# Expert rows ordered once by a one-hot matmul, and half of the down projection in plain fp32

**Profile.** One profiled execution on the slowest core, in us unless ns is written; L12 is line 12 of the kernel. 1 busy time (PEld: TensorE's weight loads), 2 busy tenths in 40 slices (PEclk: granted clock), 3 DMA queues, 4 the chain that ended last, 5 costly groups with the idle time before them and its releaser, 6 DMA issues.

```text
span 1725.8 us, 25912 instructions
## 1 busy us (share of the span) xinstructions
PE 1543.4 (89%) x7790; PEld 1197.2 (69%) x7790; DVE 1339.2 (78%) x1601; ACT 1249.2 (72%) x1652; POOL 238.9 (14%) x120
## 2 busy tenths in 40 slices
PE   6999999998996899999999999989999999999982
PEld 5999999965785666666666666666666666666651
DVE  3544664432645799999999999999999999999985
ACT  4433633333444799988999899989998999899982
POOL 3000000000200011221121211221122112211210
PEclk9999999965897999999999999999999999999996
DMA  9866565411343699999999999999999999999974
GB/s 219 208 174 170 147 171 147 147 49 49 132 171 113 226 356 364 370 371 357 363 363 373 366 357 364 373 361 355 372 372 365 360 368 374 363 360 352 378 275 147
DMA packets 271095, 487.79 MB, mean 283 GB/s; under 512 B 14080, under 2 KB 112432, under 8 KB 253376
## 3 DMA queue, kind: packets, MB, share of 16 engines
q1 hardware_dynamic: 267424, 478.52, 80.0%
q0 software_dynamic: 3632, 8.76, 1.8%
HBM read 480.94 MB, written 18.87 MB: 290 GB/s over the span
## 4 chain that ended last, share of the span: by engine, by line
PE 59%; DVE 15%; issue 13%; ACT 10%; DMA 1%; DVEq 1%; ACTq 0%; SPq 0%; POOLq 0%
PE bank L1649 12%; PE bank L1650 10%; DVE lo L352 10%; PE bank L1381 6%; PE bank L1383 5%; PE bank L1382 5%; ACT hi L344 4%; PE bank L1628 4%; PE bank L1639 3%; ACT ylo L775 2%; PE bank L1682 2%; PE bank L1574 2%; PE bank L1575 2%; PE bank L1576 2%; DVE gsum L1249 1%
## 5 line engine op out<-in xcount | busy, mean ns | idle before, releaser
L352 DVE TENSOR_TENSOR lo<-raw,hi 128x1024 fp32r<-128x1024 f32 x898 | 1050.2, 1216 | 240.6 <-ACT hi L344 236.4
L344 ACT CAST hi<-raw 128x1024 fp32r<-128x1024 f32 x898 | 903.3, 1051 | 233.8 <-PE bank L1383 172.7
L1649 PE MATMUL bank<-hi,xs 128*128 128x512 f32 x1024 | 417.4, 408 | 32.2 <-DVE lo L352 32.2
L1650 PE MATMUL bank<-lo,xs 128*128 128x512 f32 x1024 | 404.4, 395 | 0.0
L1649 PE MATMUL bank<-hi,hs 128*128 128x512 f32 x512 | 230.0, 449 | 38.4 <-DVE lo L352 37.3
L1649 PEld LDWEIGHTS bank<-hi,xs 128*128 128x128 f32 x1024 | 192.1, 188 | 100.2 <-DVE lo L352 57.4
L1381 PE MATMUL bank<-uh,hi 128*128 128x272 f32 (+1 forms) x784 | 227.6, 290 | 5.7 <-DVE lo L352 2.9
L1383 PE MATMUL bank<-uh,lo 128*128 128x272 f32 (+1 forms) x784 | 226.1, 288 | 0.0
L1382 PE MATMUL bank<-ul,hi 128*128 128x272 f32 (+1 forms) x784 | 226.0, 288 | 0.0
L1650 PEld LDWEIGHTS bank<-lo,xs 128*128 128x128 f32 x1024 | 192.8, 188 | 40.1
L1650 PE MATMUL bank<-lo,hs 128*128 128x512 f32 x512 | 203.0, 397 | 0.0
(11 more groups left out here) (280 smaller groups left out, 1414.0 us busy)
## 6 DMA issues: line engine op xcount, KB each, us to landing
raw<-in_w_exp_gate_dram SPq DMA_DIRECT2D x128, 1024.0 KB, 7.8
raw<-in_w_exp_up_dram SPq DMA_DIRECT2D x128, 1024.0 KB, 7.2
raw<-in_w_exp_down_dram SPq DMA_DIRECT2D x128, 1024.0 KB, 6.9
raw<-in_w_in_dram SPq DMA_DIRECT2D x48, 1024.0 KB, 6.1
raw<-in_w_out_dram SPq DMA_DIRECT2D x16, 1024.0 KB, 5.0
yk<-expert_rows SPq DMA_DIRECT2D x8, 512.0 KB, 8.1
resid<-in_x_dram SPq DMA_DIRECT2D x1, 2048.0 KB, 9.0
resid<-in_x_dram POOLq DMA_DIRECT2D x1, 2048.0 KB, 8.1
```

Of the source, the lines that this page charges most:

```text
L344: act.copy(hi[g % SPLIT][:, :], raw[slot(c)][:, s * HALF:(s + 1) * HALF]).then_inc(hi_ready, 1)
L352: dve.tensor_tensor(lo[g % SPLIT][:, :], raw[slot(c)][:, s * HALF:(s + 1) * HALF], hi[g % SPLIT][:, :].bitcast(F32), ALU.subtract).then_in ...
L1649: pe.matmul(o[:, :], k, part(hi[g % SPLIT], i % 2, 512), start=first(i), stop=False)
L1650: ins = pe.matmul(o[:, :], k, part(lo[g % SPLIT], i % 2, 512), start=False, stop=last(i))
```

**Starting point.**

- time, median of 3 runs: 1723.77 us (1722.65 to 1726.69)
- span of the profiled execution: 1725.8 us
- PE busy: 1543.4 us (89%), 7790 matmuls
- DVE busy: 1339.2 us (78%)
- ACT busy: 1249.2 us (72%)
- DMA: 487.79 MB, mean 283 GB/s, 271095 packets
- of them under 2 KB, under 8 KB: 112432, 253376
- L352 `lo`, DVE: 898 instructions, 1050.2 us
- L344 `hi`, ACT: 898 instructions, 903.3 us

**Task.**

```python
def hier_moe(u, w_rg, b_rg, w_re, b_re, w_g, w_u, w_d):
    # u: 256 tokens x 2048; top-1 group, top-2 experts in it: combine (tokens, 4, 8)
    ...
    y = jnp.zeros((B * L, D), f32)
    for g in range(N_GROUPS):
        hg = jax.nn.silu(jnp.einsum('nd,edf->nef', xt, w_g[g])) * jnp.einsum('nd,edf->nef', xt, w_u[g])
        y = y + jnp.einsum('nef,efd->nd', hg * combine[:, g, :, None].astype(hg.dtype), w_d[g])
```

**Change tried.**

- The 512 pairs of token and expert get a place in expert order (`seat`). A one-hot matrix of 256 x 512 is multiplied once with the high and the low part of the rows, which gives all rows, transposed and in expert order, in `xall`. For an expert, ScalarE and VectorE cut its 64 columns out of `xall` at an offset read from `window` and split them into `xs`.
- In a step down of e-1 comes behind gate and up of e.
- Of down's four units two are split as before, but into three products with 64 stationary columns (high x high, low x high, high x low). The other two are multiplied in fp32 straight from `raw`, without `hi` and `lo`.
- The results need no addition of two halves: ScalarE copies them.
- Gate and up are loaded with four neighbouring rows per partition, 8 KB in one run, instead of four runs of 2 KB.

```diff
+        xall = u2_area("xall", [P, KD, 2 * SEQ + SLOTS])
...
-                    load_unit(sp, w[e, q * 512:(q + 1) * 512, :].rearrange("(k p) n -> p k n", p=P), c + q, m)
+            def rows_of(w, e, q):
+                return w[e, q * 512:(q + 1) * 512, :].rearrange("(p k) n -> p k n", k=4)
...
+                        if j in (4, 5):
+                            sp.wait_ge(native_used, 2 * (n - 2) + j - 3)
+                        else:
+                            sp.wait_ge(lo_ready, (step_unit(j + 6, n - 1) if j < 6 else step_unit(j - 6, n)).h + 2)
+                        load_step(e, j, n)
... ScalarE
+            for k in range(0, KD, 2):
+                act.wait_ge(xall_mm, k + 1)
+                ins = act.copy(xall[:, k, 0:2 * SEQ], bank[2 + k % 4][:, :])
+                ins.then_inc(xall_a, 1)
...
+            def result(n):
+
+                act.wait_ge(native_used, 2 * n + 2)
+                act.wait_ge(idx_ready, n + 1)
                 for q in range(4):
-                    act.copy(ylo[:, 512 * q:512 * (q + 1)], bank[2 + q][SLOTS:P, :]).then_inc(ylo_ready, 1)
+                    ins = act.copy(yrow[:, 512 * q:512 * (q + 1)], bank[2 + q][0:SLOTS, :]).then_inc(y_ready, 1)
...
+                def step(e, later):
                     n = E * r + e
+                    at = at_of(e)
+                    act.wait_ge(halves_used, step_unit(0, n).h)
+                    expert_rows_hi(at, slice(0, KD)).then_inc(xs_hi, 1)
+                    up_lo(n - 1)
+                    for j in range(8 + SPLIT_DOWN):
+                        hi_of(act, step_unit(j, n))
+                        if j == 1 and later:
+                            result(n - 2)
+                        if j == 4:
+                            hidden_out(n - 1)
                         if j == 5:
+                            act.wait_ge(h_ready, n)
                             gate_lo(n)
                         if j == 6:
                             gate_silu(n)
... VectorE
+            for t in range(TT):
+                own(dve.tensor_scalar(onehot[:, t, :], place[:, :], seat[:, t, 0:1], None, ALU.is_equal))
+                dve.scalar_tensor_tensor(out=onehot[:, t, :], in0=place[:, :], scalar=seat[:, t, 1:2],
+                                         in1=onehot[:, t, :].bitcast(F32), op0=ALU.is_equal,
+                                         op1=ALU.add).then_inc(onehot_ready, 1)
...
+                    dve.wait_ge(xs_hi, (E - 1) * r + e)
+                    expert_rows_lo(at, slice(0, KD)).then_inc(xs_ready, 1)
+                    hidden(n - 1)
+                    for j in range(8 + SPLIT_DOWN):
+                        lo_of(dve, step_unit(j, n))
... TensorE
+            pe.wait_ge(onehot_ready, TT)
+            for k in range(KD):
...
+                for u in (u2h, u2l):
                     for t in range(TT):
+                        ins = pe.matmul(bank[2 + k % 4][:, :], u[:, t, cols], onehot[:, t, :],
+                                        start=(u is u2h and t == 0), stop=(u is u2l and t == TT - 1))
...
+                    pe.matmul(o, hs[:, q, 0:SLOTS], part(hi[g], i % 2, 512), start=(q == 0), stop=False)
+                    pe.matmul(o, hs[:, q, SLOTS:2 * SLOTS], part(hi[g], i % 2, 512), start=False, stop=False)
+                    ins = pe.matmul(o, hs[:, q, 0:SLOTS], part(lo[g], i % 2, 512), start=False, stop=False)
...
+            def down_native(q, u):
+
+                pe.wait_ge(raw_in[u.slot], 16 * u.turn + 16)
+                for i in range(4):
+                    ins = pe.matmul(bank[2 + i][0:SLOTS, :], hf[:, q - SPLIT_DOWN, :], part(raw[u.slot], i, 512),
+                                    start=False, stop=(q == 3))
+                ins.then_inc(native_used, 1)
...
+                def step(e, later):
                     n = E * r + e
+                    pe.wait_ge(xs_ready, (E - 1) * r + e)
+                    pe.wait_ge(gate_ready, n)
                     for q in range(4):
+                        rows_unit(0, q, step_unit(q, n))
                         if q == 2:
                             hidden_t(n - 1)
+                    for q in range(4):
+                        rows_unit(1, q, step_unit(4 + q, n))
...
+                    if later:
+                        pe.wait_ge(y_ready, 4 * E * r + 4 * (e - 1))
+                    down([step_unit(8 + q, n) for q in range(4)], n - 1)
```

More of the change, by code:

```diff
@@ L78, in hybrid_layer @@
     PER = 12
-    U_STEP = U_EXP + 8
+    SPLIT_DOWN = 2
     assert GLA_BLOCKS % RAW == 0 and NB % RAW == 0 and PER % RAW == 0
+    assert 2 * SEQ == 512 and 0 < SPLIT_DOWN < FE // P
     assert KD * P == UNIT and FE == 512 and D == 2048 and 2 * RAW % SPLIT == 0
@@ L180, in hybrid_layer @@
         rowid = ex("rowid", [P, TT, E + 1])
-        pick = ex("pick", [P, TT, 3 * SLOTS], F32R)
-        idn = ex("idn", [SLOTS, 1], U32)
+        pick = ex("pick", [P, TT, SLOTS])
+        idn = ex("idn", [SLOTS, E], U32)
         idx = ex("idx", [SLOTS, 1], U32)
         nil = ex("nil", [SLOTS, 1], U32)
+        place = ex("place", [P, 2 * SEQ])
+        onehot = ex("onehot", [P, TT, 2 * SEQ], F32R)
+        upto = ex("upto", [P, E])
+        first = ex("first", [P, E])
+        seat = ex("seat", [P, TT, 2])
+        window = ex("window", [P, E], U32)
         empty = ex("empty", [P, 1])
@@ L360, in load_unit, with expert_unit_at, first_unit, step_unit @@
                          source).then_inc(raw_in[slot(c)], 16)
+        Unit = namedtuple("Unit", "slot turn h0 h")
+        X0 = 2 * U_EXP
+        FIRST_HALVES, STEP_HALVES = 16, 16 + 2 * SPLIT_DOWN
+        ROUND_HALVES = E * STEP_HALVES
+        ROUND_TURNS = E * PER // RAW
+        def expert_unit_at(u, halves_before, turns, more):
+            u += U_EXP
+            return Unit(u % RAW, turns + u // RAW, halves_before, more + halves_before)
+        def first_unit(i, r):
+            return expert_unit_at(i, X0 + 2 * i, ROUND_TURNS * r, ROUND_HALVES * r)
+        def step_unit(j, n):
+            return expert_unit_at(8 + j - PER, X0 + FIRST_HALVES + 2 * j - STEP_HALVES, PER // RAW * n, STEP_HALVES * n)
+        def last_unit(q, r):
+            return expert_unit_at(E * PER - 4 + q, X0 + ROUND_HALVES - 2 * SPLIT_DOWN + 2 * q, ROUND_TURNS * r,
+                                  ROUND_HALVES * r)
+        def hi_of(act, u):
+            act.wait_ge(raw_in[u.slot], 16 * u.turn + 16)
+            for s in range(2):
+                act.wait_ge(halves_used, u.h + s - SPLIT + 1)
+                act.copy(hi[(u.h0 + s) % SPLIT][:, :], raw[u.slot][:, s * HALF:(s + 1) * HALF]).then_inc(hi_ready, 1)
+        def lo_of(dve, u):
+            for s in range(2):
+                dve.wait_ge(hi_ready, u.h + s + 1)
+                dve.wait_ge(halves_used, u.h + s - SPLIT + 1)
+                dve.tensor_tensor(lo[(u.h0 + s) % SPLIT][:, :], raw[u.slot][:, s * HALF:(s + 1) * HALF],
+                                  hi[(u.h0 + s) % SPLIT][:, :].bitcast(F32), ALU.subtract).then_inc(lo_ready, 1)
         STRAIGHT = U_IN + RAW
@@ new lines, in load_step, with steps_and_last @@
+            def load_step(e, j, n):
+                load(step_unit(j, n), columns_of(e - 1, j - 8) if j >= 8 else rows_of(wg if j < 4 else wu, e, j % 4))
+            def steps_and_last(r):
+                for j in range(PER):
+                    before = first_unit(2 + j, r) if j < 6 else step_unit(j - 6, E * r + 1)
+                    sp.wait_ge(lo_ready, before.h + 2)
+                    load_step(1, j, E * r + 1)
+                with sp.Fori(2, E) as e:
+                    n = E * r + e
+                    for j in range(PER):
+                        if j in (4, 5):
[3 more added lines that the diff above has]
+                        load_step(e, j, n)
+                for q in range(4):
+                    sp.wait_ge(lo_ready, step_unit(6 + q, E * r + E - 1).h + 2)
+                    load(last_unit(q, r), columns_of(E - 1, q))
@@ L452, in _ @@
+            for i in range(8):
+                sp.wait_ge(lo_ready, X0 + 2 * (i - RAW) + 2)
+                load_first(i, 0)
+            steps_and_last(0)
             sp.wait_ge(routed, 1)
@@ L455, in _ @@
                 with sp.Fori(1, n_rounds) as r:
-                    one_round(2 * E * r)
+                    for i in range(8):
+                        if i in (4, 5):
+                            sp.wait_ge(native_used, 2 * E * r + i - 5)
+                        elif i < 2:
+                            sp.wait_ge(native_used, 2 * E * r + i - 3)
+                        elif i < 4:
+                            sp.wait_ge(lo_ready, last_unit(i - 2, r - 1).h + 2)
+                        else:
+                            sp.wait_ge(lo_ready, first_unit(i - 6, r).h + 2)
+                        load_first(i, r)
+                    steps_and_last(r)
             sp.wait_ge(scattered, 16 * E * n_rounds)
@@ new lines, in at_of, with gate_lo, gate_silu, up_lo @@
+            def at_of(e):
```

(182 more changed lines are left out.)

215 lines of the change are left out of this document (104 added, 111 removed).

**Effect.** Run time went down by 4.7%.

| | before | after |
|---|---|---|
| time, median of 4 runs | 1725.23 us | 1644.32 us (1643.68 to 1645.18) |
| ratio to before | | 0.9531, 95% interval 0.9517 to 0.9544 |
| span of the profiled execution | 1725.8 us | 1643.5 us |
| PE busy | 1543.4 us | 1529.0 us, 7054 matmuls |
| DVE busy | 1339.2 us | 1150.8 us |

The change makes the kernel 80.9 us faster. Of 21 later runs of the kernel before, made beside the experiments, two took 1698 us at a mean granted clock of 0.977 and the others 1722 to 1728 us at about 0.96, which widens the intervals of the last two experiments, and the first experiment has no interval, as its five runs are divided likewise (one of 1703.60 us at 0.976, the others about 1732 us at 0.956). An expert's step is repeated 31 times, so its length comes first.

A forecast was written before the change was run, and what follows sets the result against it. VectorE's queue was taken to bound the step, with transfers close behind; a 32.2 us step saves 84 us over 31 steps, the start costs 17, the ends return 7: net 74 us, 1650 us, range 1618 to 1700.

The forecast's parts named there:

- VectorE's queue of halves: Old expert step: 24 halves of 1.16 us, four result sums and the hidden values fill the 34.9 us on VectorE.
- TensorE's work as 29.5 us: New step: fewer picks and transposes, but dearer native matmuls, bring TensorE's sum to about 29.5 us.
- 27.6 us of VectorE's work: New step: VectorE needs 20 x 1.16 + 1.16 + about 3.2 us.
- 3 us at the handover: End of a new step: VectorE waits about 3 us for six matmuls and ScalarE's copy before rows are rewritten.
- 1.5 us of gaps: New step: the small gaps seen in the old step, 1.5 us, stay.
- its last term: VectorE's new step: about 3.2 us of work beside 20 halves and one further 1.16 us.
- The estimate of 7.4 us for eight native matmuls: TensorE's new step: eight native matmuls at four passes of 0.23 us, where sixteen split ones cost 3.7 us.
- the transfers close behind: New step: at 406 GB/s with 8 KB pieces the transfers need 31.0 us, just under the step's length.
- The way to the other side: Transfers stay at 360 GB/s, step at 34.9 us, only start costs remain: about 1732 us; chance of slower 0.10.
- the dearer start: Before the first expert: 64 matmuls, their evictions, the one-hot and longer routing replace 16 picks, about 17 us more.
- a smoother first gate and up: First expert's gate and up run smoother; with the saving at the kernel's end it gives back 7 us.
- a shorter tail: End of the kernel gets shorter; with the saving at first gate and up it gives back 7 us.

The follow-up runs named there:

- the last two experiments: Kernel after with all four units of down split: 1787.87 us, ratio 1.0451; kernel before with rows picked for expert 0 alone: 1681.83 us, ratio 0.9833.
- the first experiment: Kernel before with gate and up loaded in 8 KB runs and the transposes matched, nothing else changed: 1732.22 us beside 1725.91 us.

**Why the prediction was right, and which terms of it were off.**

The main cause of the 80.9 us is the step of one expert, which fell from 34.87 to 31.60 us, 31 times; and in the new order of work it is the half of down multiplied in fp32 straight from the load that brought it below the old length. With that half split again and all else of the change kept, the kernel took 1787.87 us, 143.6 us more than the kernel after and 62 us more than the kernel before. The native half takes four of 24 halves off VectorE, 4.9 us of its work in a step, and it gives TensorE 7.08 us of work while the rows of the next expert are put in place. Which of the two weighs more was not tried. Without the native half TensorE stood still for 5.10 us a step and its granted clock was 0.63 for 6 us behind that, so the 143.6 us hold the price of the lower clock too.

The single placing of the rows has its own part. With the picking left out of every step but the first, the kernel before took 1681.83 us beside 1725.82 us, 44 us less. In place of the picking the change has 18.1 us more ahead of the first expert and, in each step, a subtraction of 1.22 us on VectorE, 38 us over 31 steps, so how much of the 44 us the placing alone would keep is open. The new order adds waits: with all of down split, VectorE waited 5.0 us in a step where it had waited 2.2 us before. Neither the native half in the old order nor the placing alone was run.

**What bounds the kernel.** The prediction said that VectorE's queue of halves fills the old step. Right: with half of every expert load left out, the kernel before took 1726.53 us, beside 1725.91 us with all bytes, and with the picking of rows left out the step went to 33.51 us, of which VectorE was busy 32.42. For the new step it took VectorE's work and waits as the limit, 32.2 us, and TensorE's work as 29.5 us. There this reading was off: TensorE is busy 30.94 of 31.60 us, and of the chain that ended last about 83% of a step lies on it. With half of every expert load left out the kernel after took 1642.95 us, so the transfers in 8 KB runs did not set it either.

**The step after.** Forecast: 27.6 us of VectorE's work, 3 us at the handover, 1.5 us of gaps, 32.2 us, 84 us over 31 steps. Measured: 26.5 us of work and 5.1 us of waits (3.4 at the handover, 1.7 for ScalarE), 31.60 us, and 102.2 us less over the 31 steps between ScalarE's first and last copy of an `up` result. The terms nearly made up for each other: the work was 1.1 us less, the waits 0.6 us more. The work was forecast too large by its last term, about 3.2 us beside the halves and the rows, where about 2.1 us were measured. So the gain of the steps was forecast 18 us too small.

**TensorE's work.** The estimate of 7.4 us for eight native matmuls, at four passes of 0.23 us, met 7.08 us. The Trainium skill, FP8 and Floating Point Precision, section TensorE Precision Notes, says that true fp32 takes four passes through the array. The trace comes near: the weight loads of the native matmuls, two to a product, are 0.43 us apart, which makes 0.86 us for 512 columns against 0.23 us from start to start for an fp32r product, 3.7 times as long. The sum of 29.5 us was 1.4 us too small all the same. It names no term for the third product of each split part: the two split units of down take 24 products in place of 16, and 8 x 0.23 us are 1.8 us. That TensorE is the next limit is read from the trace and was not tested.

**The runs of 8 KB.** Here a reading failed. The prediction took the 10 us slices of the old profile at 345 GB/s for what 2 KB pieces can deliver, and 406 GB/s for what 8 KB pieces can, and called the transfers close behind. They followed the engines' demand: with gate and up in 2 KB runs again, the new kernel drew 397 GB/s and took 1657.79 us. The runs gave 13.5 us of the gain in the faster step and, added to the kernel before by themselves, none (1732.22 us beside 1725.91 us). The way to the other side, transfers held at 360 GB/s, failed by the same numbers; its price was also mis-added, as 1724 us and the 17 us of the dearer start make 1741 us and not 1732.

**Start.** Forecast 17 us more before the first expert; measured 18.1 us (567.68 to 585.81 us).

**Give-back at the ends.** Forecast 7 us together, from a smoother first gate and up and from a shorter tail. The first half was right, 28.3 to 20.7 us, 7.6 us. The tail went the other way: from the last `up` copy to the last result 15.6 us became 25.9 us. The step that failed is "a shorter tail". Down of expert e-1 now stands behind gate and up of e, so the native half of the last down but one and the whole last down were still to be done at the end, with 14.2 us of native matmuls (two times 7.08); before, only one down was left. With all of down split in the same order this stretch took 19.9 us, so about 6 us of the 10.4 us come with the native half and 4.3 us with the order. The ends with the last 1.0 us thus gave -1.8 us instead of +7.

Sum: forecast 84 - 17 + 7 = 74 us; measured in stretches of the two profiles 102.2 - 18.1 + 7.6 - 10.4 + 1.0 = 82.3 us. That the total came within 6 us of the 1650 us forecast is in part luck: the steps gave 18 us more than forecast, the ends 9 us less.

**What to carry to other kernels.**

Where weights are split into two parts by VectorE so that TensorE may go fast, try to multiply some of them unsplit. Here, for 1,024 columns and 64 rows, the split way cost VectorE 1.16 us, ScalarE about 1 us and TensorE six products of 0.23 us, 1.4 us; the native way cost TensorE 1.7 us and the other two nothing. The price falls on TensorE, which had 3.1 us of a step to spare before and has 0.7 us now. In this kernel the native products stand where an operand is being rewritten, so that TensorE has work through the handover.

A DMA share near 1 doesn't name the transfers as the limit; leave half of the bytes out once and look. In the sum remember that work put later in a step is still to be paid after the last one, and count the products of every part that is multiplied in another way than before.

**What the runs showed of the hardware that was not expected.**

- The DMA share was 0.99 to 1.00 both at 365 GB/s (before) and at 401 GB/s (after), and at 185 GB/s, with half of the bytes, still 0.61, the step being the same 34.87 us. The Trainium skill, Perfetto Trace Analysis, section Identifying the Most-Contended Engine, calls occupancy misleading for the DMA engines and asks for HBM utilization instead. The runs agree with the first part: a share of 0.99 went with 365 GB/s and with 401 GB/s, and with half of the bytes the time of the kernel before was the same (ratio 0.9998).
- After TensorE stood still for 5.10 us in each step of the kernel with all of down split, the granted clock was 0.63 over the next 6 us, so it spent part of them at 1.2 GHz, with products 0.43 us apart where they are 0.23 us apart at 2.4 GHz; over that kernel's whole span it averaged 0.907, against 0.951 in the kernel after.
